# Leaving out constant TensorE products in the seams between stages of a two-model transformer block

## The diff under test

The two `keep_busy` calls of the joined norm go, and the one ahead of `first_products` in three stages (the first model's front, the second model's front, the gated projection). The other calls of `keep_busy` stay: in the opening norm, in the attention stages, and behind two other stages.

```diff
@@ joined_norm_stage, block.tensor
             pe.wait_ge(*after.updated(2))
             if modulate:
                 over_partitions(m, (m.mod_accs[:, 0, :], m.mod_accs[:, 1, :]), 1).then_inc(mod_summed, 1)
-            else:
-                keep_busy(m, 2, 2)
             groups = ((after.total, sq[:, 0, :]), (after.ready(KD - 2), sq[:, KD - 2, :]), (after.ready(KD - 1), sq[:, KD - 1, :]))
             root_sums(m, pe, groups, 0).then_inc(summed, 1)
-            keep_busy(m, 2, 3)
             spread_roots(m, pe, root, inverted, spread_done)
@@ first_front_stage, block.tensor
             pe.sem_inc(chunk_done, 1)
-            keep_busy(m, 4, 2)
             first_products(pe, m, (bank(0), bank(1)), hi_ready, lo_ready, src_hi, src_lo, chunk_done, lag=4)
@@ front_stage, block.tensor
             pe.sem_inc(chunk_done, 1)
-            keep_busy(m, 3, 2)
             first_products(pe, m, (bank(0), bank(1)), hi_ready, lo_ready, src_hi, src_lo, chunk_done, lag=4)
@@ gated_up_stage, block.tensor
             pe.sem_inc(chunk_done, 1)
-            keep_busy(m, 6, 2)
             first_products(pe, m, (m.ps[:, 0, :], m.ps[:, 1, :]), hi_ready, lo_ready, src_hi, src_lo, chunk_done, lag=4)
```

## The program it belongs to

```python
def rms_norm(x, g):
    xf = x.astype(jnp.float32)
    y = xf * lax.rsqrt(jnp.mean(xf * xf, axis=-1, keepdims=True) + NORM_EPS)
    return (y * g.astype(jnp.float32)).astype(x.dtype)
...
def hybrid_layer(...):
    h = rms_norm(x, g_mix)
    z = h @ w_in
    ...
    x = x + (g_a * o_a + g_b * o_b + g_c * o_c) @ w_out
    h = rms_norm(x, g_ffn)
    x = x + jnp.square(jax.nn.relu(h @ w_ff1)) @ w_ff2
    return x
...
def second_block(...):
    for l in range(DEPTH):
        ...
        h = _rmsnorm(x, norm1_g[l]) * (1.0 + sc1) + sh1
        x = x + g1 * _mixer(h, ...)
        h = _rmsnorm(x, norm2_g[l]) * (1.0 + sc2) + sh2
        x = x + g2 * _conv_ffn(h, ...)
    return _rmsnorm(x, final_g)
```

## The kernel as it stood

| what | value |
|---|---|
| median of 3 runs | 3492.75 us (3488.75 to 3493.33) |
| the profiled execution, its own time | 3494.79 us |
| its span in the profile | 3491.5 us |
| mean granted TensorE clock | 0.985 of full |
| TensorE matmul busy | 3406.2 us (98%) |
| VectorE busy | 2022.3 us (58%) |
| ScalarE busy | 1440.8 us (41%) |
| GpSimd busy | 1580.9 us (45%) |
| records of `keep_busy` (L370) | 114 (57 products, two records each) |

### One profiled run, no edit

One profiled execution on the slowest core, in us unless ns is written; L12 is line 12 of the kernel. 1 busy time (PEld: TensorE's weight loads), 2 busy tenths in 40 slices (PEclk: granted clock), 3 DMA queues, 4 the chain that ended last, 5 costly groups with the idle time before them and its releaser, 6 DMA issues. The chain is left out here.

```text
span 3491.5 us, 44285 instructions
## 1 busy us (share of the span) xinstructions
PE 3406.2 (98%) x15840; PEld 2806.5 (80%) x15840; DVE 2022.3 (58%) x3203; ACT 1440.8 (41%) x2514; POOL 1580.9 (45%) x827
## 2 busy tenths in 40 slices
PE   9999999999999999999999999999999999999998
PEld 7877787888888777878888877888878877788887
DVE  5774666112367756651224666759864666658963
ACT  3256743232333567442323447333333447333332
POOL 3446454444434573644443641435543641435543
PEclk9999999999999999999999999999999999999999
DMA  4311123232332111332343221532343221533322
GB/s 170 109 55 37 37 91 115 90 102 93 107 110 97 49 43 43 102 110 96 111 146 112 68 91 49 181 121 98 137 146 127 67 91 37 187 115 108 129 97 99
DMA packets 96890, 346.65 MB, mean 99 GB/s; under 512 B 12640, under 2 KB 13408, under 8 KB 96096
## 3 DMA queue, kind: packets, MB, share of 16 engines
q1 hardware_dynamic: 96736, 344.62, 28.6%
HBM read 338.15 MB, written 6.29 MB: 99 GB/s over the span
## 5 line engine op out<-in xcount | busy, mean ns | idle before, releaser
L310 POOL TENSOR_TENSOR weights_lo<-arena,weights_hi 128x1024 fp32r<-128x1024 f32 x466 | 1180.5, 2534 | 1534.8 <-ACT weights_hi L282 1393.1
L282 ACT ACTIVATE weights_hi<-arena 128x1024 fp32r<-128x1024 f32 x490 | 517.2, 1056 | 629.1 <-PE ps L786 383.4
L382 PE MATMUL ps<-moving_hi,weights_hi 128*128 128x512 f32 x2176 | 545.3, 393 | 3.3 <-ACTq L275 1.8
L382 PE MATMUL ps<-moving_lo,weights_hi 128*128 128x512 f32 x2176 | 538.0, 389 | 0.0
L382 PE MATMUL ps<-moving_hi,weights_lo 128*128 128x512 f32 x2176 | 537.9, 389 | 0.0
L382 PEld LDWEIGHTS ps<-moving_hi,weights_hi 128*128 128x128 f32 x2176 | 405.7, 188 | 91.8 <-ACT weights_hi L282 4.0
L382 PEld LDWEIGHTS ps<-moving_hi,weights_lo 128*128 128x128 f32 x2176 | 408.3, 188 | 84.1
L382 PEld LDWEIGHTS ps<-moving_lo,weights_hi 128*128 128x128 f32 x2176 | 407.3, 188 | 84.2
L331 DVE TENSOR_TENSOR moving_lo<-arena,moving_hi 128x512 fp32r<-128x512 f32 x196 | 198.4, 1062 | 193.2 <-ACT moving_hi L326 193.2
L1265 ACT ACTIVATE arena<-ps,arena 128x512 f32<-128x512 f32 (+1 forms) x320 | 166.4, 526 | 117.2 <-DVE arena L1229 117.0
L2670 DVE SCALAR_TENSOR_TENSOR arena<-ps,arena 128x512 f32 x64 | 44.1, 692 | 294.5 <-PE ps L382 272.6
(11 more groups left out here) (391 smaller groups left out, 5366.8 us busy)
## 6 DMA issues: line engine op xcount, KB each, us to landing
arena<-wstream SPq DMA_DIRECT2D x532, 512.0 KB, 3.3
arena<-modw SPq DMA_DIRECT2D x64, 512.0 KB, 3.7
arena<-modw_first SPq DMA_DIRECT2D x32, 512.0 KB, 4.1
layer_input<-arena SPq DMA_DIRECT2D x2, 2048.0 KB, 10.6
arena<-layer_input SPq DMA_DIRECT2D x2, 2048.0 KB, 8.2
arena<-xT SPq DMA_DIRECT2D x4, 512.0 KB, 5.5
outT<-arena SPq DMA_DIRECT2D x8, 256.0 KB, 2.1
arena<-con SPq DMA_DIRECT2D x1, 1285.0 KB, 10.5
```

The lines of the kernel that those rows point to most:

```text
L282: m.nc.scalar.activation(m.w_hi[:, j % 2, :], slab(m, base + at), ACT.Copy).then_inc(hi_ready, 1)
L310: m.nc.gpsimd.tensor_tensor(m.w_lo[:, j % 2, :], slab(m, base + (j if at is None else at)), m.w_hi[:, j % 2, :].bitcast(F32), ALU.subtract)\
L382: mm = m.nc.tensor.matmul(bank, unit_tile(w, k), a[:, k, :], start=(p == 0 and k == 0), stop=(p == 2 and k == KD - 1))
```

## Measured

Change in run time: +0.34%.

The changed kernel took 3501.92 us (median of 9 runs, 3497.25 to 3506.7) beside 3488.75 us for the kernel before (9 runs, 3484.49 to 3493.33): a ratio of 1.0034, 95% interval 1.0025 to 1.0043, so 13 us slower. The prediction was 3497 us, with 3489 to 3505 as its range; "slower by over 0.2%", which is what came, had a chance of 0.28.

A forecast was written before the change was run, and what follows sets the result against it. TensorE, busy for 98% of the span, was taken to bound the kernel. A direct gain of 2.2 us against a clock loss near 6.5 us gave net +4 us, so 3497 us, between 3489 and 3505.

The forecast's parts named there:

- slower by over 0.2%: Outcome class for the whole kernel's time, chance 0.28, beside within 0.2% at 0.67 and faster by over 0.2% at 0.05.
- the clock would work against the change: At the projections' first products: with the seam's gaps empty, TensorE's lower clock level reaches into them.
- The size of the clock's cost: At up to six projection entries: 10 us lost in all, two thirds of it counted, near 6.5 us.
- The price of 1.7 us per entry: In a projection's first products: half of 3.4 us at the lower clock level is lost.
- 3.4 were reckoned: Time at the lower clock level in a projection's first products, taken to last as long again as in the seam.
- the strongest way to be wrong on the slower side: All six entries start at the lower level, falls come earlier, each loses 2 us: 12 - 2.2, about 3503 us.
- +4 us: Forecast net change of the whole kernel's time, direct gain against clock loss, called too small to matter.
- The direct gain: In the seams, from products lying on the path: 2 x 0.8 + 6 x 0.1, some 2.2 us.
- the pair ahead of the root sums: Ahead of the gated projection: delays the root sums about 0.8 us, twice; free in the closing and second-pass seams.
- the three products between these and the spreading of the root: In the joined norms: hold TensorE to 3108.62 against VectorE's end at 3108.55, costing 0.1 us at most, six times.

## Review

### Why the prediction was right in its mechanism and wrong in the size of two terms

**The main cause.** The changed kernel is slower because TensorE runs much of the first products of its projections at 1.2 GHz instead of 2.4 GHz. The six groups of first products took 81.93 us in the changed kernel's trace against 70.95 before, at a granted clock of 0.79 to 0.89 against 1.00; in a second pair of traces it was 80.24 against 70.94. With only the twelve products ahead of the projections left out, the kernel took 3499.73 us against 3491.84; with only the 26 products inside the norms left out it took 3488.09 us, faster than before. So the harm comes from the twelve that stood in the wait for ScalarE's first tile, which were off the path and looked free.

**How much of the 13 us that explains.** Averaged over the two pairs of traces, the spans differ by 8.7 us. The groups lose 10.1 us, the stretches ahead of them give back 4.0, the closing norm loses 1.0, and stages without any edit take 1.6 more, which is no more than two executions of one kernel differ by. So the seams carry 7.1 of the 8.7 us. That the medians differ by 13 and these four executions by less is not accounted for by any trace.

**That the clock would work against the change** was right, and so was how: the engine falls to the lower level inside the seam in any case (0.81 of full over 9 us, with the products there) and, without them, has not come back when the projection starts. In the changed kernel the clock was 0.50 in the 4.09 us ahead of the gated projection and 0.54 in its first 6.36 us. The Trainium skill says on its page "TensorE: Matmul & The Clock Gate", in the section "What's actually happening", that "the default state is throttled, and activity releases the throttle". The trace agrees: 0.50 through the wait, 1.00 again only after some 6 us of products.

**The size of the clock's cost was the step that failed.** The prediction took 10 us for all six entries at the lower level and counted two thirds, 6.5 us. The traces show 11.0 and 9.3 us: six of six entries in one execution and five of six in the other. Discounting was the mistake; an entry that escapes is the exception. The price of 1.7 us per entry was near the mean, 1.8 us in the first pair. The gated entries lost 2.3 and 2.7 us there, because the lower clock lasted longer in them: 0.54 over 6.36 us is some 5.9 us at the lower level, where 3.4 were reckoned. What the prediction named as the strongest way to be wrong on the slower side, all six entries at the lower level and about 2 us lost at each, 3503 us, is close to what came at the entries; the measured 3501.92 us lies inside the range only because that case had been allowed for. The forecast itself, +4 us and "too small to matter", was a third of the 13 us measured.

**The direct gain was mis-sized, too.** It was put at 2.2 us: 2 x 0.8 for the pair ahead of the root sums (the matmuls that sum the squares), and 6 x 0.1 for the three products between these and the spreading of the root. The pair was read rightly: in the two seams ahead of the gated projection the root sums began 0.95 us earlier without it, and in the other two that had it they waited for VectorE with it and without. The three in the middle were not. Their end, 3108.62, was read from the row of their weight loads; their matmuls held TensorE until the spreading began at 3109.14, 0.6 us behind VectorE's last step. Over the six joined norms the spreading began 0.1 to 1.3 us behind that step in the first trace of the kernel before, and 0.05 to 0.06 us behind it in the changed kernel. Ahead of the second pass the three products held the engine for 2.70 us in one execution, at a clock of 0.50, and the spreading began 1.2 us late; in another, at 1.00, it began 0.05 us behind VectorE. Added up, the middle products cost 5.1 and 4.5 us in the two traces of the kernel before, not 0.6.

**Part of that gain went to the clock as well.** Over the five seams that have a joined norm ahead of a projection, the two terms come to 7.0 and 6.4 us in the two pairs of traces. Up to the first product these seams got shorter by only 4.8 and 0.8 us, because the one-column matmuls, the spreading and what hangs on them then took longer at the lower clock. With the opening norm's seam and the groups behind, the net over the six was +3.8 and +8.6 us. That the first is close to the forecast +4 is luck: a gain and a cost that were both taken too small.

**What was not in the sum.** The closing norm lost 0.7 and 1.2 us, since its root sums now meet a falling clock.

**The two halves are not independent.** One half alone is 3.8 us faster, the other 7.9 us slower, and both together 13 us slower rather than 4.1. Why is not shown. The entries explain little of it: leaving out only the products ahead of the projections cost 7.0 us there, only those in the norms 1.5 us, both 11.0 and 9.3 us. That five products ahead of each projection and none in the norms put the entries back at 1.00 (69.48 us for the six groups) confirms the main cause from the other side; that kernel still took 2.8 us more than before, because five outlasted ScalarE and moved the first product back, in one seam from 4.09 to 5.64 us behind the start of the spreading.

### What to carry to other kernels

A constant product in a wait of TensorE isn't priced by its place on the path: read the granted clock of the group of matmuls behind the wait, with it and without it, and compare that group's length. Here such products earned their keep directly ahead of dense work and as long as the wait lasted (two products, where the wait without them is about 2 us). The same products between small dependent steps held up the step behind them by up to 1.3 us; leaving out those alone made the kernel 3.8 us faster, though its trace doesn't show where. To tell when a group of matmuls frees the engine, read the row of the matmuls and the start of what comes next, not the row of their weight loads. Before trusting one pair of profiles on an effect of a third of a per cent, place each profiled execution within its runs: here one pair showed 4 us and the other 13.4.

### What was unexpected of the hardware

The clock also falls while the trace shows TensorE busy without a break: a front of the kernel before begins with 32 one-column matmuls at a mean clock of 0.94 (1896.27 to 1899.96), and through the 24 one-column root sums right behind them the engine was busy for all of 5.12 us at 0.50.

```profile
1899.96:1905.08 5.12, 5.12 (x26) 5.12 (x26) 0.34 (x2) 0.63 (x1) 0.00 (x0) 0.50 0.00 0
```

So the busy share alone did not tell the clock of this stretch. The same program also loses its clock in different places from one execution to the next: in the kernel before, the 32 small matmuls of the first attention stage took 5.46 us in one execution and 3.79 us in another, and the opening's entry ran at 0.88 in one execution of the changed kernel and at 1.00 in the other.
